# Late weights asked for later, another order of TensorE's first tile, and buffers of their own for the last tile's x

### What is the reference?

```
mod = silu(c) @ w_ada + b_ada;  shift, scale, gate = split(mod, 3)
h   = layer_norm(x) * (1 + scale) + shift              # x: (4, 8192, 1024)
u_a, z_a, glu_b, z_b = split(h @ w_in + b_in)          # 512, 512, 1024, 512
# mixer A: causal means over 2, 4, 8, 16 tokens, one window per group of 128 channels
y_a = (group_linear(pool(u_a) - u_a, w_pool) + b_pool) * ls_pool * silu(z_a)
# mixer B: GLU, causal depthwise conv of 31 taps, norm, silu, pointwise
v   = glu_b[:, :512] * sigmoid(glu_b[:, 512:])
v   = silu(layer_norm(dwconv31(v) + b_dw) * ln_conv_g + ln_conv_b)
y_b = (v @ w_pw + b_pw) * silu(z_b)
y   = concat(y_a, y_b) @ w_out + b_out                 # 1024 x 1024
out = layer_norm(2**0.25 * x + gate * y) * ln_post_g + ln_post_b
```

### What was edited?

Three things are done.

1. Loads at the start. The first five blocks of x are asked for at once (blocks 3 and 4 go into `fbuf[0]` and `fbuf[1]`); blocks 5 to 7, the gate's bias row and b_out wait for the modulation (`mod`). On GpSimd's queue w_pw, w_pool, the gate part of w_ada (`wg`) and w_out are no longer asked for behind w_in, but in tile 0 after `window_sums(0, 0)`, and after the phase copies of tile 0 have landed.
2. Tile 0 on TensorE. The order is u, za, zb, convolution, transposes of tile 1, statistics (before: u, za, convolution, statistics, zb, gate, transposes). The gate matmuls go into tile 1 between the groups a and pw; the fold is spread over VectorE's tile 1. On VectorE all eight `conv_weights` come ahead of the modulation.
3. The last tile's x for the residual goes into `xin[0..2]` and `ubuf`, free by then, and is asked for in the middle of tile 7 and not after earlier stores. The last two affines are on VectorE (before: one).

```diff
 (xslot, fslot: which buffer a block has)
+            if n in (3, 4):
+                r = n - 3
+                return fbuf[r], ..., "d_xf%d" % r, 16, None
...
+            i = n - 4 * (NT - 1)
+            if i < 3:
+                return xin[i][:], ..., "d_l%d" % i, 16, "d_stl%d" % i, None
+            return (ubuf[:].rearrange("p a b -> p (a b)")[:, 0:D], ..., "d_l3", 16, "d_stl3", n - NF)
 (SyncE)
-            for n in range(3):
+            for n in range(5):
                 load_x(n)
-            for n in range(3, 5):
+            e.wait_ge(S["mod"], 1)
+            for n in range(5, 8):
                 load_x(n)
             (gate row, b_out)
-            for n in range(5, 8):
-                load_x(n)
...
+                if k == NT - 1:
+                    for s in range(3):
+                        load_f(4 * k + s)
                 to_channels(k)
+                if k == NT - 1:
+                    load_f(4 * k + 3)
...
-            load_f(4 * b)
-            load_f(4 * b + 1)
             store(4 * (b - 1) + 2)
             store(4 * (b - 1) + 3)
-            load_f(4 * b + 2)
-            load_f(4 * b + 3)
 (TensorE, tile 0)
+                if k == 0:
+                    za; zb; conv; transposes(1, 0..3); stats
+                    continue
 (TensorE, tile 1, behind the groups a)
+                if k == 1:
+                    e.wait_ge(S["rep"], 8)
+                    e.wait_ge(S["d_wg"], 16)
+                    (gate matmuls, two groups)
 (ScalarE, tile 0)
+                    za_out, zb_out, square (4 each), norm_x(nx + 3), h_out (8), std_c, lnv_out (4)
 (VectorE)
+                if k == 1:
+                    gate_row()                 # ahead of yb_out, ya_out
...
+                    fold(0); fold(1)           # ahead of pooled_out(1, 0)
+                    fold(2)                    # behind conv_out(1, 1)
+                    fold(3) to fold(7)         # ahead of conv_norm(1)
...
+                    last_affine(4 * k + 2)
+                    last_affine(4 * k + 3)
 (GpSimd)
-            e.dma_start(out=wg, ...); e.dma_start(out=wpw[:], ...); e.dma_start(out=wpool[:], ...)
-            e.wait_ge(S["mod"], 1)
-            for kc in range(8):
-                e.dma_start(out=wout[:, kc, :], ...)
...
                 window_sums(k, 0)
+                if k == 0:
+                    e.wait_ge(S["d_v8"], 128)
+                    e.dma_start(out=wpw[:], ...)
+                    e.dma_start(out=wpool[:], ...)
+                    e.wait_ge(S["xn"], 5)
+                    e.dma_start(out=wg, ...)
+                    e.wait_ge(S["mod"], 1)
+                    for kc in range(8):
+                        e.dma_start(out=wout[:, kc, :], ...)
                 if more:
                     rs_x(nx + 2)
                     rs_x(nx + 3)
...
-            for s in range(3):
-                rs_f(4 * b + s + 1)
-                affine(4 * b + s)
+            rs_f(4 * b + 1)
+            affine(4 * b)
+            affine(4 * b + 1)
+            rs_f(4 * b + 2)
+            rs_f(4 * b + 3)
```

More of the change, by code:

```diff
@@ L73, in pf_groups @@
             order += [("uh", 0, j) for j in range(4)]
[L74 to L80, removed]
+            order += [(kind, 0, j) for kind in ("u", "za", "zb", "cv") for j in range(4)]
+            order += [("st", 0, 0)]
+            continue
+        if k == 1:
+            order += [("gate", 0, 0), ("gate", 0, 1)]
+        order += [("pw", b, j) for j in range(4)] + [("gl", b, j) for j in range(4)]
+        order += [(kind, k, j) for kind in ("u", "cv", "za") for j in range(4)]
         order += [("st", k, 0)]
         order += [("zb", k, j) for j in range(4)]
-        if k == 0:
-            order += [("gate", 0, 0), ("gate", 0, 1)]
-        elif k < NT - 1:
+        if k < NT - 1:
             order += [("op", b, i) for i in range(8)]
@@ L239, in build_nc, with xslot, fslot @@
         boutst = gpbt[0:1, D:2 * D]
-        def xcount(n):
-            return 16 * (n // 3 + 1)
+        def xslot(n):
+            if n in (3, 4):
+                r = n - 3
+                return fbuf[r], fst[r], fmv[r], fve[r], frs[r], fnm[r], "d_xf%d" % r, 16, None
+            m = n if n < 3 else n - 2
+            r = m % 3
+            last = None if m < 3 else n - 5 if m < 6 else n - 3
+            return xin[r][:], lst[r], lmv[r], lve[r], lrs[r], lnm[r], "d_xin%d" % r, 16 * (m // 3 + 1), last
+        def fslot(n):
+            i = n - 4 * (NT - 1)
+            if i < 0:
+                r = n % NF
+                return (fbuf[r], fst[r], fmv[r], fve[r], frs[r], fnm[r], "d_f%d" % r, 16 * (n // NF + 1),
+                        "d_st%d" % r, n - NF if n >= NF else None)
+            if i < 3:
+                return xin[i][:], lst[i], lmv[i], lve[i], lrs[i], lnm[i], "d_l%d" % i, 16, "d_stl%d" % i, None
+            return (ubuf[:].rearrange("p a b -> p (a b)")[:, 0:D], fst[3], fmv[3], fve[3], frs[3], fnm[3],
+                    "d_l3", 16, "d_stl3", n - NF)
         def sp(e):
             def load_x(n):
-                r = n % 3
-                if n >= 3:
-                    e.wait_ge(S["xn"], n - 2)
+                xt, _, _, _, _, _, sem, _, last = xslot(n)
+                if last is not None:
+                    e.wait_ge(S["xn"], last + 1)
                 if n == 0:
-                    e.dma_start(out=xin[0][0:HL, :], in_=x[0:HL, :]).then_inc(S["d_xin0"], 16)
+                    e.dma_start(out=xt[0:HL, :], in_=x[0:HL, :]).then_inc(S[sem], 16)
                 else:
                     r0 = HL + (n - 1) * 128
-                    e.dma_start(out=xin[r][:], in_=x[r0:r0 + 128, :]).then_inc(S["d_xin%d" % r], 16)
+                    e.dma_start(out=xt, in_=x[r0:r0 + 128, :]).then_inc(S[sem], 16)
             def load_f(n):
-                r = n % NF
-                if n >= NF:
-                    e.wait_ge(S["d_st%d" % r], 16 * (n // NF))
+                ft, _, _, _, _, _, sem, _, st, _ = fslot(n)
+                i = n - 4 * (NT - 1)
+                if i == 3:
+                    e.wait_ge(S["pooled"], 4 * NT)
+                elif i >= 0:
+                    e.wait_ge(S["xn"], 4 * NT + 1)
+                elif n >= NF:
+                    e.wait_ge(S[st], 16 * (n // NF))
                 else:
@@ L264, in load_f @@
                 r0 = HL + n * 128
-                e.dma_start(out=fbuf[r], in_=x[r0:r0 + 128, :]).then_inc(S["d_f%d" % r], 16)
+                e.dma_start(out=ft, in_=x[r0:r0 + 128, :]).then_inc(S[sem], 16)
             def store(n):
-                r = n % NF
-                if n < 4 * NT - 1:
+                ft, _, _, _, _, _, _, _, st, _ = fslot(n)
+                i = n - 4 * (NT - 1)
+                if i < 2:
                     e.wait_ge(S["aff"], n + 1)
                 else:
-                    e.wait_ge(S["affd"], 1)
-                e.dma_start(out=y[n * 128:(n + 1) * 128, :], in_=fbuf[r]).then_inc(S["d_st%d" % r], 16)
+                    e.wait_ge(S["affd"], i - 1)
+                e.dma_start(out=y[n * 128:(n + 1) * 128, :], in_=ft).then_inc(S[st], 16)
             def to_phases(k):
@@ L330, in sp @@
             for r in range(NF):
-                e.wait_ge(S["d_st%d" % r], 16 * NT)
+                e.wait_ge(S["d_st%d" % r], 16 * (NT - 1))
+            for r in range(4):
+                e.wait_ge(S["d_stl%d" % r], 16)
         def pe(e):
@@ L500, in pe @@
                         ins.then_inc(S["gmod"], 1)
+                if k > 0:
+                    pointwise(b)
+                    for g in range(4):
+                        group_linear(b, g)
+                for j in range(4):
+                    in_proj("u", k, j, j)
+                if k == 0:
+                    for j in range(4):
+                        in_proj("za", k, j, 4 + j)
+                    for j in range(4):
+                        in_proj("zb", k, j, 16 + j)
+                    for i in range(4):
+                        conv(k, i)
                     for q in range(4):
                         transposes(1, q)
-                elif k < NT - 1:
+                    stats(k)
+                    continue
+                for i in range(4):
+                    conv(k, i)
+                for j in range(4):
+                    in_proj("za", k, j, 4 + j)
+                stats(k)
+                for j in range(4):
+                    in_proj("zb", k, j, 16 + j)
+                if k < NT - 1:
                     transposes(k + 1, 0)
@@ L525, in norm_x @@
             def norm_x(n):
-                r = n % 3
+                xt, _, _, _, rs, nm, _, _, _ = xslot(n)
                 np_ = HL if n == 0 else 128
@@ L656, in act @@
                         za_out(k, j)
+                    for j in range(4):
+                        zb_out(k, j)
+                    for i in range(4):
+                        square(k, i)
+                    norm_x(nx + 3)
+                    for c in range(8):
+                        h_out(k + 1, c)
+                    std_c(k)
```

(141 more changed lines are left out.)

31 lines of the change are left out of this document (11 added, 20 removed), and 3 rows, old and new, of the table SEMS.

### Where does the old version spend its time?

The page is one execution under the profiler, slowest core; times in us unless marked ns, Lnnn a source line. Parts: engine busy times, 40 slices in busy tenths (PEclk is TensorE's granted clock), DMA queues, the critical chain, the costliest instruction groups (busy, mean ns, idle before and its releaser), DMA issues.

```text
span 642.4 us, 12763 instructions; the slowest of 8 cores (630.3 to 642.4 us)
## 1 busy us (share of the span) xinstructions
PE 537.5 (84%) x4258; PEld 273.7 (43%) x4313; DVE 407.4 (63%) x609; ACT 294.3 (46%) x386; POOL 314.0 (49%) x311
## 2 busy tenths in 40 slices
PE   0044885889999999999999899999999999898930
PEld 0031435435544554455444543464346534553310
DVE  4538804877568766775677468846884677247454
ACT  2341352653746364736483557355734662353021
POOL 8002013511728471857186606752675467513676
PEclk9999997989999999999999899999999999899975
DMA  8999999514421462147213920293027201602342
GB/s 154 198 210 170 154 194 204 107 65 139 162 34 66 152 214 33 66 138 227 34 66 95 269 35 34 71 287 73 33 69 231 34 34 63 203 11 57 102 161 98
DMA packets 42546, 76.22 MB, mean 119 GB/s; under 512 B 4561, under 2 KB 26705, under 8 KB 42354
## 3 DMA queue, kind: packets, MB, share of 16 engines
q1 hardware_dynamic: 32594, 59.74, 31.9%
q0 software_dynamic: 9888, 15.66, 15.9%
HBM read 64.57 MB, written 16.78 MB: 127 GB/s over the span
## 4 chain that ended last, share of the span: by engine, by line
PE 65%; DMA 13%; issue 6%; DVE 6%; POOL 4%; SPq 2%; ACT 2%; DVEq 0%; ACTq 0%; POOLq 0%
PE pF L369 39%; PE pF L437 13%; DMA win<-w_in 8%; PE pF L391 5%; DMA xin<-x 3%; PE pF L438 2%; PE pT L356 2%; SPq L283 2%; DMA fball<-x 1%; PE pF L414 1%; PE pF L400 1%; DVE arena L745 1%; PE pF L403 1%; POOL fball L1060 1%; POOL fball L1058 1%
## 5 line engine op out<-in xcount | busy, mean ns | idle before, releaser
L369 PE MATMUL pF<-hT,win 128*128 128x512 bf16 x1246 | 284.5, 386 | 14.6 <-DMA win<-w_in 8.2
L369 PEld LDWEIGHTS pF<-hT,win 128*128 128x128 bf16 x1280 | 125.2, 99 | 165.2 <-issue 26.4
L437 PE MATMUL pF<-wout,arena 128*128 128x512 bf16 x434 | 104.3, 380 | 1.5 <-issue 1.1
L596 ACT ACTIVATE fball<-fball,fstat 128x1024 f32<-128x1024 f32 x32 | 39.7, 1239 | 96.5 <-DVE fstat L833 96.3
L1058 POOL TENSOR_TENSOR fball<-fball,gpbt 128x1024 f32<-128x1024 f32 x31 | 72.9, 2353 | 12.5 <-ACT fball L596 12.5
L1060 POOL TENSOR_TENSOR fball<-fball,gpbt 128x1024 f32<-128x1024 f32 x31 | 72.9, 2352 | 4.4
L532 ACT ACTIVATE xn<-xin,lstat 128x1024 bf16<-128x1024 f32 x32 | 39.6, 1241 | 71.4 <-DVE lstat L727 71.3
L816 DVE SCALAR_TENSOR_TENSOR fball<-fball,pF 128x512 f32<-128x512 f32 x64 | 43.7, 683 | 44.1 <-PE pF L438 33.1
L1030 POOL TENSOR_TENSOR scr<-ubuf 128x527 f32<-128x527 f32 x32 | 34.1, 1065 | 63.2 <-ACT ubuf L561 40.3
L437 PEld LDWEIGHTS pF<-wout,arena 128*128 128x128 bf16 x448 | 39.9, 98 | 49.6 <-issue 9.5
L391 PE MATMUL pF<-v,wconv 128*128 128x64 bf16 x1280 | 41.7, 195 | 12.5 <-issue 6.7
(11 more groups left out here) (110 smaller groups left out, 685.1 us busy)
## 6 DMA issues: line engine op xcount, KB each, us to landing
xin<-x SPq DMA_DIRECT2D x32, 512.0 KB, 8.8
fball<-x SPq DMA_DIRECT2D x32, 512.0 KB, 8.0
y<-fball SPq DMA_DIRECT2D x32, 512.0 KB, 2.8
win<-w_in POOLq DMA_DIRECT2D x5, 1024.0 KB, 60.7
v<-vsrc SPq DMA_DIRECT2D x64, 68.0 KB, 2.6
arena<-arena SPq DMA_DIRECT2D x64, 64.0 KB, 2.4
wout<-w_ada POOLq DMA_DIRECT2D x4, 512.0 KB, 16.0
arena<-w_ada POOLq DMA_DIRECT2D x4, 512.0 KB, 34.8
```

The costliest lines, as they stand in the source:

```text
L369: ins = e.matmul(bk[:], lhsT=win[:, kc, m * 128:(m + 1) * 128], rhs=hT[:, kc, :], start=(kc == 0), stop=(kc == 7))
L437: e.matmul(bk[:], lhsT=lhs, rhs=wout[:, kc, h * 512:(h + 1) * 512], start=(kc == 0), stop=False)
L596: e.activation(out=fbuf[r], in_=fbuf[r], func=AF.Identity, bias=fnm[r][:], scale=frs[r][:]).then_inc(S["fin"], 1)
```

### How long did it take before?

| what | value |
|---|---|
| time, median of three | 640.3 us |
| the profiled execution's own time | 643.9 us |
| its span on the slowest core | 642.4 us (cores: 630.3 to 642.4) |
| TensorE busy | 537.5 us (84%) |
| VectorE busy | 407.4 us (63%) |
| GpSimd busy | 314.0 us (49%) |
| ScalarE busy | 294.3 us (46%) |
| GpSimd affine, first and second pass over a block | 2353 and 2352 ns, 31 times each |
| input projection, wait for w_in ahead of it | 8.2 us |

### What did the forecast say?

After the start the kernel was taken as bound by TensorE, the change acting only on its two ends. Sum: 640.3 - 11 (end) + 2.7 (start) = 632.0 us, range 626.5 to 637.0.

### Did it help?

New time over old: 1.0137, so slower.

The changed kernel is slower: ratio 1.0137 of the kernel before, 95% interval 1.0109 to 1.0165, so 649.4 us where the kernel before takes 640.6 us (ratio times 640.6, as all times below; about 8.8 us more).

What follows compares the result with a forecast made beforehand.

Steps and rivals of the forecast that it cites:

- the start: Start of the kernel with gate matmuls and fold in tile 1: 2 to 3 us slower, between 4 faster and 6 slower.
- The gain at the end: End of the kernel: last store done at about 631 instead of 642.4 us, so 11 us less.
- the mechanism and the sign of the stall: Start: GpSimd's instruction for the third x block slips from 83.44 to near 92 us; TensorE stalls some 8 us.
- the wait for v that goes: Start: TensorE's 5.75 us wait for the phase copies of v should go, filled by zb.
- an earlier begin: Start: the first tile may begin up to 3.6 us earlier, as three x loads and the gate row move back.
- The forecast named this wait: Tile 1's sig groups: lnv, and with it their banks, come no earlier; no size of its own.
- the fold falls into tile 1: Tile 1: gate matmuls and the fold now fall there; no size of its own in the sum.
- the sentence on the other side: Tile 1, in the slower case: the fold holds up the convolution by 5 us more.
- Four affines from 598.7 us to about 618: End: GpSimd has four affines of two 2.35 us passes each, 19 us, ahead of its last short operations.
- Both waits go: End: the two last loads' waits for a store, 4.21 and 4.39 us on the path, go.
- The strongest way to the other side: Start and tile 1: stall 15 us instead of 8, fold 5 more, eating the 11 us: about 643 us.

### Why was the prediction wrong?

It said 632.0 us, 626.5 to 637.0, faster with a chance of 0.88. The kernel takes 649.4 us. The step that failed first is the start, put at 2 to 3 us slower in sum with tile 1's new work in it: it is 13.9 us slower, 7.3 us up to tile 0's pointwise and 6.6 us in tile 1. The gain at the end, put at 11 us, is 5 us.

**The main cause.** Two new waits at the start outweigh the gain at the end. First, a root of about 1 us on GpSimd, which the third x block of the next tile needs, now stands behind a wait for the phase copies of v and eleven DMA issues. ScalarE's norm of that block stands behind the root, and the ScalarE passes that free PSUM banks stand behind the norm. TensorE idles 7 to 11 us. With the root alone moved ahead of the wait, the changed kernel fell from 649.4 to 638.8 us, by 10.6 us. Second, the multiplication of w_out by the gate (the fold) moved from the gap between tiles 0 and 1 into VectorE's tile 1, ahead of the convolution's norm. With the fold cut to a sixteenth of its columns the changed kernel fell by 5.3 us; in the kernel before the same cut gave 1 us. With the root moved ahead and the fold cut it took 633.6 us, 7 us less than the kernel before.

**Right: the mechanism and the sign of the stall.** The chain from the root over ScalarE's norm and u_out(1) (its read of the second u group out of PSUM) to a free bank for TensorE's last za group was forecast, with the copies landing near 86 us (84.7), the issues done near 92 us (91.4) and a stall of some 8 us (6.9 to 11.2 us on six cores, median 9.4).

**Mis-sized: the way to tile 0's pointwise.** The step "I put the start at 2 to 3 us slower in sum" failed already here: that point comes at 150.3 us and not at 143.1, 7.3 us later. Against the stall of 8 us the forecast had set a gain of 5 to 6 us, from the wait for v that goes and an earlier begin. The stall costs about 11 us: with the root moved ahead, the point came at 139.2 us. 9.4 us are idle time (median of six cores), and one term had been left out, the clock: the 40 matmuls behind the stall took 10.8 us (median) instead of 8.8. In the profile's windows on core 3 the granted clock of TensorE is 0.83 of full (a stretch partly at 1.2 and partly at 2.4 GHz) from 95 to 106 us in the changed kernel, right behind the idle stretch, and 1.00 from 84 to 95 us with the root moved ahead; on this core the 40 matmuls took 10.48 us, where 32 take 7.07 us at full clock (so 40 take 8.8). The page TensorE: Matmul & The Clock Gate of the Trainium skill tells in its section "HAM oscillation — how this bites in real kernels" of a clock that falls in the waits between groups of matmuls, so that the next group starts slowly; these rows agree.

The rest of the new order is worth 3.8 us without the stall (139.2 against 143.1), less than the 5 to 6 us set against it. Of the first projection's earlier start (48.9 us against 55.1 on core 3) most is given back, and the u groups start at 75.4 us against 76.2: TensorE waits again, 2.67 us, for w_in ahead of the a groups. And it waits 9.0 to 9.5 us in tile 1's sig and a groups: ScalarE has `sig` of tile 1 behind lnv (the last step of tile 0's convolution branch) in its order, and lnv comes late, since the statistics now run after zb and the transposes, and behind them come VectorE's norm and the transfers of its result, for which ScalarE waits 10.55 us on core 3. The forecast named this wait and gave it no number of its own.

**Missed: tile 1.** The prediction said that the fold falls into tile 1 and gave it no term of its own in the sum; a price stood only in the sentence on the other side, as 5 us for a delay of the convolution. It is 6.6 us in the profile (tile 1 at 71.1 us instead of 64.4) and 5.3 us in the times. VectorE's timeline in tile 1 of the changed kernel, core 3:

```profile
175.15 1.28 DVE L901 SCALAR_TENSOR_TENSOR wout<-wout,colt,gpbt 128x1024 bf16<-128x1024 bf16 x1
176.35 8.29 DVE L904 TENSOR_TENSOR wout<-wout,gpbt 128x1024 bf16<-128x1024 bf16 x4
184.56 0.21 DVE L838 COPY meansb<-pF 128x64 f32<-128x64 f32 x1
```

The convolution itself was not held up, but what follows it. TensorE's output projection waited 1.01 us for the fold's last row. The statistics were ready at 176.2 us, and VectorE took them up at 184.56 us. ScalarE's root, its h for the next tile behind it, and TensorE's transposes behind that all came later: 2.44 and 0.73 us more of idle time on TensorE. In the kernel before, VectorE did the fold at 124.6 to 134.0 us and still waited for TensorE 2.39 us afterwards, up to 139.4 us: there was slack for it.

**Mis-counted: the end.** "Four affines from 598.7 us to about 618" was wrong (an affine is GpSimd's two last passes over a block). The affine at 598.7 us is that of block 25, so GpSimd has five (blocks 25 to 29) ahead of the last roots, 23.8 us and not 19, and with the roots and one gap between them they take 27.7 us (604.97 to 632.65 us on core 0 of the changed kernel). "Both waits go" came true, but the two transfers of 4.2 and 4.4 us had not cost their length: GpSimd filled most of it with affines and was idle only in gaps of 0.6 to 1.8 us (core 0). The end gained 5.1 us (56.8 to 51.7 us), by the new end put alone into the kernel before, and not 11; that kernel took 633.4 us, 7.2 us less, of which some 2 us fall into the middle of the kernel and within the spread of its cores.

Sum by the profiles: start +7.3, tile 1 +6.6, end -5.2, together +8.7 us; measured +8.8 us, and between tile 1's and tile 7's pointwise the median core takes 372.1 us against 372.2. The strongest way to the other side (a longer stall and 5 us for the fold, 643 us) had named two of these three terms, and slower in all had a chance of 0.05: the mechanisms were there, and the price of the fold belonged in the sum.

### What carries over to other kernels?

Before an engine is given a wait or a row of DMA issues, look at what stands behind it in its own order: a root of 1 us behind them cost 11 us three engines away. Work that is free in one gap is not free elsewhere; move it only into a stretch in which its engine waits, and give every moved piece a term in the sum. At the end of a kernel, count the operations of the engine that works without gaps before taking transfers off: a transfer on the chain beside a nearly busy engine is worth the gaps, not its length.

### What did the runs show of the hardware?

Fold and window sums slow each other. VectorE's `tensor_tensor` fold of a bf16 row of 1024 took 1.15 us in the kernel before, after GpSimd's window sums had ended (four in 4.61 us), and 2.07 us beside them in tile 1 (four in 8.29 us). GpSimd's window sum of 1.05 us took 1.85 us in the same stretch:

```profile
173.25 1.05 POOL L1097 TENSOR_TENSOR scr<-scr 128x521 f32<-128x521 f32 x1
...
179.49 1.85 POOL L1097 TENSOR_TENSOR scr<-scr 128x521 f32<-128x521 f32 x1
```

With the fold cut to 64 columns the last four window sums of tile 1 took 1.11, 1.13, 1.05 and 1.27 us; beside the full fold they took 1.97, 1.86, 1.85 and 2.07 us. So it is the fold that slows them. The page SBUF — State Buffer of the Trainium skill, section "Who interferes with whom", says that a VectorE instruction with two SBUF inputs contends with a GpSimd instruction that reads SBUF, and calls the ports that the two share an exclusive lock; both lengths nearly doubling agrees with that. So the fold's 9.5 us of work (4.85 and 4.61 us for four pieces each before) were about 13 us in tile 1: 2.48, 1.27, 1.28 and 8.29 us.

The clock made the waits dearer a second time. Of the six cores of the changed kernel two took 69.4 us for tile 1, with a granted clock of 1.00 throughout on core 3 (151 to 206 us); the other four took 71.1 to 71.3 us, with 0.93 from 181 to 206 us, and the output projection behind the waits shows where the clock was low, here on core 1:

```profile
191.81 0.95 PE L386 MATMUL pT<-ident,xn 128*128 128x128 bf16 x8 [0.73 <-ACT hT L581]
192.55 3.26 PE L467 MATMUL pF<-wout,arena 128*128 128x512 bf16 x8
...
196.06 1.90 PE L467 MATMUL pF<-wout,arena 128*128 128x512 bf16 x8
```

Eight matmuls take 3.26 us and the next eight 1.90 us. Waits of 1.17, 2.44 and 0.73 us stood ahead of them; on core 0, with the same three waits, the same eight took 1.89 us. What decides it was not tried.

Also open is why the kernel with the root moved ahead and the fold cut ended no earlier than the kernel before with the new end alone (633.6 and 633.4 us, with intervals of 3 and 2 us either way), though it was 3.6 us ahead at tile 0's pointwise. The profiles show where the lead went: 2.1 us of it from tile 1's pointwise to tile 7's (372.1 against 370.0 us for the median core), a stretch that spreads from 367.4 to 376.9 us among the cores of these two profiles; what spreads it was not tried.
